# Neighbourhood attention on eight cores: whole 128-row value products over a padded last chunk, heads 896 columns apart, edge tiles transposed by two transfers

## Chip, cores and metric

The program runs on the 8 NeuronCores of one Trainium2 chip. Each core computes one batch element with the same instructions on its own data, and the cores exchange nothing. The metric is the device time in microseconds (us) of the slowest core.

## What is computed

A backbone of four layers over 2048 latent tokens (a grid of 32 rows of 64) and 256 context tokens, width 1024. Layers 0 and 2 mix tokens with a chunked, bidirectional gated linear attention (GLA), layers 1 and 3 with 2-D neighbourhood attention. Cut to the part that matters here:

```python
def one_row(inp):                       # na_latent: 16 heads, head width 64
    r, q_r = inp
    r_start = jnp.clip(r - kh // 2, 0, rows - kh)      # kh = 8 rows, kw = 16 columns
    k_g = k_band[:, :, band_idx]; v_g = v_band[:, :, band_idx]
    s_loc = jnp.einsum('bhqd,bhqkd->bhqk', q_r, k_g) + bias
    s_ctx = jnp.einsum('bhqd,bhcd->bhqc', q_r, kc)     # all 256 context keys
    p = jax.nn.softmax(jnp.concatenate([s_loc, s_ctx], -1).astype(jnp.float32), axis=-1)
    return (jnp.einsum('bhqk,bhqkd->bhqd', p[..., :kh * kw], v_g)
            + jnp.einsum('bhqc,bhcd->bhqd', p[..., kh * kw:], vc))
```

Then the heads are joined, multiplied by silu(g) and by `w_out`, and a gated residual and a layer norm follow. In layer 1 the context tokens attend too, over the context keys alone.

## The kernel before

**Tiles and passes.** An attention layer (`na`) goes over 8 passes p, one for each pair of heads (hp = 0, 1; a head has 64 of the 128 partitions of `UT` and `KT`). A pass goes over tiles of 128 queries, two grid rows each: 16 latent tiles, and in layer 1 the two context tiles after them. T is 18 in layer 1 and 16 in layer 3, and n = p * T + i numbers the tiles of a layer.

**Keys of a tile** (`na_tile`). The 12 middle tiles of a pass (i = 2 to 13) score 832 keys: 512 of eight rows, 256 of context, and 64 of a ninth row. Cut in chunks of 128 for the product with the values these are 7 chunks, of which the last has 64 rows only. The edge tiles (i = 0, 1, 14, 15) have 768 keys, 6 whole chunks. The context tiles (i = 16, 17) have 256 keys, 2 chunks. `na_w` is 128 times the number of chunks: 896, 768 or 256.

**One tile's way.** (1) TensorE scores it: L771, `UT` by `KT` over 64 rows of the array, both heads interleaved, into the two PSUM regions `S[0]` and `S[1]`; there is one region per head, so tile n+1 waits for `v_m(n, 1)`. (2) VectorE adds the bias table and takes the maximum, head by head, from PSUM into a buffer of a ring of three (`Sx_of`): L1301 for middle and context tiles, L1306 and L1310 for the edge tiles, whose table lies in pieces. The end of it is `v_m`. (3) ScalarE takes exp with the row sum, one head at a time, into the bf16 buffer `E_of(n)`, one of a ring of three (L1026). Head 1 starts `na_w` columns behind head 0. (4) SyncE (SP) waits for the second head's exp and transposes both heads with one DMA transpose (L1692) into `PT(n)`, one of a ring of four. (5) TensorE multiplies the chunks of `PT(n)` by `V` (L790): per head 7, 6 or 2 matmuls of 64 columns, accumulated in PSUM bank 6. (6) For every four tiles VectorE divides by the sum (L1276) and GpSimd multiplies by the gate (L1579); TensorE turns the result (L717).

**Padding.** Columns 832 to 896 behind each head's place in the three `E` buffers are set to zero once per layer (`g_pad`). The first 832 are written by exp for a middle tile.

**Order on TensorE.** Iteration n of the loop in `na` issues: the scores of tile n+1; one unit of projection for this pass or the next (L701 or L709, k, q, v or g); the value products of tile n-3; then, in some iterations, an extra unit: a `row` or `col` of the modulation (L528, L536; while there are any, in iterations with i % 4 of 2 or 3) and `u`, the turn of a group of four (L717, at i % 4 = 3, and at the start of a pass for the last groups). VectorE takes in iteration n the maximum of tile n+1, its part of the unit (`k`: L1248; `g`: L1255, behind a tanh of ScalarE, L998) and of the group.

**Waits on the transposes.** `d_pt(n)` is waited for by TensorE before the value products of tile n, and by ScalarE before exp of tile n+3, which writes the same `E` buffer. SP also issues table parts (L1708, middle tiles), modulation weights (L1622) and, behind the last tile, the loads of the output projection (L1737). The transposes of GLA are at L1666 and L1673.

Of the kernel before, what the change touches and what calls it, by code (L numbers as in the profile page):

```python
# [110 lines left out]
def build(H, counts):  # L111
# [129 lines left out]
    V = [carve(BF16, NT, 128)]  # L241
# [277 lines left out]
    def tensor_engine(e):  # L519
# [222 lines left out]
        def na(l):  # L742
            tiles, groups = na_tiles(l), na_groups(l)
            T, N = len(tiles), NP * len(tiles)
            main, extra, bank, before = na_ring(l)
            pe.wait_ge(v_id, 0)
            first = na_units(l, 0)
            for u in range(4, len(first)):
                hT_block(l, len(blocks) - 1)
                if u >= 8:  # L750
                    na_unit_free(l, first[u - 8])
                na_unit(l, first[u], ps[u % 8])
            for unit in first[-8:]:
                na_unit_free(l, unit)
            pe.wait_ge(v_k, l, 0, 2)
            pe.wait_ge(a_prj, l, *first[-1])
            for n in range(-1, N + 5):
                if n + 1 < N:
                    p, t = (n + 1) // T, tiles[(n + 1) % T]
                    if n >= 0:  # L760
                        pe.wait_ge(v_m, l, n, 1)
                    if n + 1 == p * T and p:
                        pe.wait_ge(v_k, l, p, 0)
                        if need(l):
                            pe.wait_ge(a_prj, l, "q", p, 0)
                    pe.wait_ge(v_k, l, p, key_block(t))
                    pe.wait_ge(a_prj, l, "q", p, query_block(t))
                    for j, (c0, key, m) in enumerate(na_tile(t)[0]):
                        for hp in range(2):
                            hs = slice(hp * 64, hp * 64 + 64)  # L770
                            ins = e.matmul(S[hp][:, c0:c0 + m], lhsT=UT[hs, p, tk(t)], rhs=KT[p % 2][hs, key:key + m], start=True, stop=True)  # L771
                            if j == len(na_tile(t)[0]) - 1:
                                ins.then_inc(*p_s(l, n + 1, hp))
                for unit in main.get(n, []):
                    na_unit_free(l, before.get(unit))
                    na_unit(l, unit, ps[bank[unit]])
                if 0 <= n - 3 < N:
                    p, i = (n - 3) // T, (n - 3) % T
                    chunks = na_tile(tiles[i])[2]
                    if i == 0:  # L780
                        pe.wait_ge(a_prj, l, "v", p, 0)
                    pe.wait_ge(a_prj, l, "v", p, key_block(tiles[i]))
                    if i % 4 == 0 and n - 3:
                        pe.wait_ge(v_o, l, *((p, i // 4 - 1) if i else (p - 1, len(groups) - 1)))
                    pe.wait_ge(d_pt[(n - 3) % 4], l, n - 3)
                    for hp in range(2):
                        w = hp * na_w(tiles[i])
                        o = (2 * (i % 4) + hp) * 64
                        for c, (c0, m, v) in enumerate(chunks):
                            ins = e.matmul(ps[6][:, o:o + 64], lhsT=PT(n - 3)[0:m, w + c * 128:w + (c + 1) * 128],  # L790
                                           rhs=V[p % 2][0:m, v, hp * 64:hp * 64 + 64], start=c == 0, stop=c == len(chunks) - 1)
                        ins.then_inc(*p_pv(l, n - 3, hp))
                for unit in extra.get(n, []):
                    if unit[0] != "sc1":
                        na_unit_free(l, before.get(unit))
                        na_unit(l, unit, ps[bank[unit]])
# [64 lines left out]
    def scalar_engine(e):  # L861
# [146 lines left out]
        def na(l):  # L1008
# [9 lines left out]
            for n in range(-1, N + 5):  # L1018
                for hp in range(2):
                    if n + 1 < N:  # L1020
                        cols = na_n(tiles[(n + 1) % T])
                        w = hp * na_w(tiles[(n + 1) % T])
                        act.wait_ge(v_m, l, n + 1, hp)
                        if n >= 2:
                            act.wait_ge(d_pt[(n - 2) % 4], l, n - 2)
                        e.activation(out=E_of(n + 1)[:, w:w + cols], in_=Sx_of(2 * n + 2 + hp)[:, 0:cols], func=AF.Exp, scale=-1.0,  # L1026
                                     bias=nm[:, (n + 1) % T, hp:hp + 1], accum_out=den[:, (n + 1) % T, hp:hp + 1]).then_inc(*a_e(l, n + 1, hp))
# [587 lines left out]
    def sync_engine(e):  # L1615
# [59 lines left out]
        def na(l):  # L1675
# [6 lines left out]
            for p in range(NP):  # L1682
                for i in range(T):
# [1 line left out]
                        sp.wait_ge(v_m, l, p * T - 1, 1)  # L1685
                        table_part(l, p + 1, (i - 2) // 6, (i - 2) // 2 % 3)
                    n = p * T + i
                    cols = 2 * na_w(tiles[i])
                    sp.wait_ge(a_e, l, n, 1)
                    if n >= 4:  # L1690
                        sp.wait_ge(p_pv, l, n - 4, 1)
                    e.dma_start_transpose(out=PT(n)[:, 0:cols].rearrange("p (a b) -> p a b", b=128),  # L1692
                                          in_=E_of(n)[:, 0:cols]).then_inc(*d_pt[n % 4](l, n, by=16))
                    for unit in extra.get(n - 1, []):
                        if unit[0] == "row":
                            ada(unit[1] + 2)
# [145 lines left out]
```

## Time and profile before

| | |
|---|---|
| median of 3 runs | 2293.63 us (2291.72 to 2397.97) |
| the profiled execution, its own time | 2292.65 us |
| its span on the slowest core, core 3 | 2290.7 us |
| spans of the eight cores | 2273.8 to 2290.7 us |
| mean granted TensorE clock of the cores | 0.938 to 0.949 |
| TensorE busy (matmul), core 3 | 1942.8 us, 85% |
| VectorE, ScalarE, GpSimd busy | 1482.8, 1513.2, 1059.3 us |
| attention of layer 1, first to last exp or transpose | about 618 to 1110 us |
| attention of layer 3 | about 1749 to 2191 us |

PE is TensorE's matmuls, PEld its weight loads, DVE VectorE, ACT ScalarE, POOL GpSimd, SPq the SyncE queue. Times in rows are us from the start of the span, durations us unless marked ns. "x14" is a run of 14 instructions shown as one; a matmul's duration runs past the start of the next, since they are pipelined. An arrow in brackets names the idle time ahead of the first instruction and who ended it.

### The profile page before, as it was taken

What the parts mean: (1) busy time and instruction counts of PE and PEld (TensorE: products, weight loads), DVE (VectorE), ACT (ScalarE), POOL (GpSimd) and SP (SyncE); (2) the same over time, 40 slices, a digit from 0 to 9 for tenths busy, and PEclk for the clock granted to TensorE, in tenths of its full rate; (3) what the DMA queues carried; (4) which work ended last, traced back from release to release, by engine and by line L of the source; (5) the groups of instructions that cost most, each with busy time, mean ns of one, the idle gap of its engine ahead of it and who ended that gap; (6) DMA issues with size and microseconds to landing.
All of it is one profiled execution on the core that took longest, in us unless ns stands there. A gap on an engine that the chain in (4) does not pass through costs nothing.

```text
span 2290.7 us, 60601 instructions; the slowest of 8 cores (2273.8 to 2290.7 us)
## 1 busy us (share of the span) xinstructions
PE 1942.8 (85%) x19536; PEld 1360.7 (59%) x19536; DVE 1482.8 (65%) x3512; ACT 1513.2 (66%) x3380; POOL 1059.3 (46%) x1131
## 2 busy tenths in 40 slices
PE   6878888779799999988797888888797999899874
PEld 4556666655466666666454666666455666666641
DVE  1356555658477777777583656566684777777765
ACT  2556676757677777776586666777486777777743
POOL 1146656569612222221495566566694222222249
PEclk9999989889999999999798989999799999999988
DMA  9653644266799999999964635443868999999965
GB/s 299 157 134 95 140 96 114 68 141 211 198 180 195 194 193 186 187 159 146 189 221 137 151 83 137 101 113 77 158 212 198 186 172 171 171 174 176 161 175 184
DMA packets 654773, 368.84 MB, mean 161 GB/s; under 512 B 558016, under 2 KB 599296, under 8 KB 654464
## 3 DMA queue, kind: packets, MB, share of 16 engines
q1 hardware_dynamic: 606992, 322.73, 65.8%
q0 software_dynamic: 45888, 37.97, 12.5%
q10 hardware_dynamic: 1584, 4.29, 0.6%
q8 instruction: 162, 2.65, 0.5%
q14 instruction: 147, 1.20, 0.2%
HBM read 215.12 MB, written 36.70 MB: 110 GB/s over the span
## 4 chain that ended last, share of the span: by engine, by line
PE 32%; issue 19%; DVE 15%; POOL 10%; DMA 10%; ACT 9%; SPq 4%; DVEq 1%; POOLq 0%; ACTq 0%
PE psum L701 6%; POOL arena L1603 5%; PE psum L709 5%; PE psum L771 4%; DVE t L1301 3%; DMA xt<-xt 3%; PE psum L790 3%; PE psum L609 3%; DVE t L1306 3%; PE psum L602 3%; PE psum L622 2%; DVE xt L1301 2%; DMA arena<-arena 2%; DVE arena L1231 2%; PE psum L817 1%
## 5 line engine op out<-in xcount | busy, mean ns | idle before, releaser
L1026 ACT ACTIVATE arena<-t,nm 128x832 bf16<-128x832 f32 (+2 forms) x273 | 260.8, 956 | 89.7 <-DVE nm L1310 46.6
L1567 POOL DMA_DIRECT2D arena<-na_w_in x192 | 104.8, 546 | 456.0 <-DVE nm L1301 296.9
L1301 DVE CUSTOM_DVE_ANT_0 t<-psum,arena 128x832 f32<-128x832 f32 (+1 forms) x272 | 263.1, 985 | 69.5 <-PE psum L771 61.1
L609 PE MATMUL psum<-arena,hT 128*128 128x256 bf16 x2304 | 276.7, 277 | 15.5 <-DVE gtb L1098 8.2
L709 PE MATMUL psum<-arena,hT 128*128 128x128 bf16 x4480 | 280.7, 222 | 0.0
L701 PE MATMUL psum<-hT,arena 128*128 128x512 bf16 (+1 forms) x1216 | 270.6, 369 | 9.1 <-ACT hT L1040 5.6
L817 PE MATMUL psum<-arena,UT 128*128 128x512 bf16 x1120 | 255.2, 387 | 26.6 <-DVE xt L1341 20.9
L709 PEld LDWEIGHTS psum<-arena,hT 128*128 128x128 bf16 x4480 | 257.8, 99 | 22.8 <-issue 9.6
L609 PEld LDWEIGHTS psum<-arena,hT 128*128 128x128 bf16 x2304 | 225.3, 99 | 51.2 <-issue 18.4
L817 PEld LDWEIGHTS psum<-arena,UT 128*128 128x128 bf16 x1120 | 110.2, 99 | 162.3 <-issue 43.1
L771 PE MATMUL psum<-arena,UT 64*128 64x256 bf16 (+4 forms) x1536 | 142.2, 284 | 74.8 <-DVE nm L1301 35.6
L701 PEld LDWEIGHTS psum<-hT,arena 128*128 128x128 bf16 x1216 | 109.8, 99 | 127.8 <-issue 22.3
L602 PE MATMUL psum<-hT,arena 128*128 128x512 bf16 (+1 forms) x640 | 157.7, 401 | 32.7 <-DVE arena L1231 19.2
L1603 POOL TENSOR_TENSOR arena<-arena,lnb 128x1024 f32<-128x1024 f32 x70 | 165.2, 2360 | 42.5 <-ACT arena L1066 42.5
L1579 POOL TENSOR_TENSOR arena<-arena 128x512 bf16<-128x512 f32 (+1 forms) x72 | 87.2, 1211 | 201.1 <-DVE arena L1276 201.1
L1605 POOL TENSOR_TENSOR arena<-arena,lnb 128x1024 f32<-128x1024 f32 x70 | 164.9, 2356 | 10.3 <-POOL arena L1603 0.4
L1231 DVE SCALAR_TENSOR_TENSOR arena<-arena,Dm,psum 128x256 f32<-128x256 f32 x272 | 121.2, 477 | 73.1 <-POOL arena L1510 46.8
L790 PE MATMUL psum<-arena 128*128 128x64 bf16 (+1 forms) x2640 | 158.2, 196 | 6.3 <-DVE arena L1276 6.0
L1301 DVE CUSTOM_DVE_ANT_0 xt<-psum,arena 128x832 f32<-128x832 f32 (+1 forms) x144 | 137.4, 954 | 34.0 <-PE psum L771 21.3
L790 PEld LDWEIGHTS psum<-arena 128*128 128x128 bf16 (+1 forms) x2640 | 128.2, 99 | 48.6 <-issue 7.8
L1437 POOL TENSOR_TENSOR arena<-arena 128x1024 f32<-128x1024 f32 (+1 forms) x40 | 85.4, 2134 | 137.0 <-DVE arena L1173 137.0
L1306 DVE CUSTOM_DVE_ANT_0 t<-psum,arena 128x512 f32<-128x512 f32 (+7 forms) x209 | 96.3, 503 | 66.9 <-PE psum L771 57.9
(145 smaller groups left out, 4072.5 us busy)
## 6 DMA issues: line engine op xcount, KB each, us to landing
adaW<-ada_w SPq DMA_DIRECT2D x81, 512.0 KB, 4.7
xs<-arena SPq DMA_DIRECT2D x54, 512.0 KB, 3.2
xt<-xs SPq DMA_DIRECT2D x34, 512.0 KB, 4.7
lnb<-rope SPq DMA_DIRECT2D x32, 512.0 KB, 5.9
xt<-xt SPq DMA_DIRECT2D x128, 128.0 KB, 4.5
arena<-na_w_in POOLq DMA_DIRECT2D x192, 64.0 KB, 4.4
arena<-natab SPq DMA_DIRECT2D x64, 176.0 KB, 4.0
arena<-xs SPq DMA_DIRECT2D x18, 512.0 KB, 4.4
```

The lines of the kernel that those rows point to most:

```text
L602: ins = e.matmul(pb[:, 0:n], lhsT=Wqk[:, j, k, :], rhs=hT[:, k, a:a + n], start=k == 0, stop=k == KC - 1)
L609: ins = e.matmul(pb[:, i * 256:(i + 1) * 256], lhsT=hT[:, k, tk(t)], rhs=W[:, k, :], start=k == 0, stop=k == KC - 1)
L701: ins = e.matmul(ps_u[:, 0:n], lhsT=Wp(w, p)[:, k, :], rhs=hT[:, k, a:a + n], start=k == 0, stop=k == KC - 1)
L709: ins = e.matmul(ps_u[:, i * 128:(i + 1) * 128], lhsT=hT[:, k, tk(t)], rhs=Wp(w, p)[:, k, :], start=k == 0, stop=k == KC - 1)
L771: ins = e.matmul(S[hp][:, c0:c0 + m], lhsT=UT[hs, p, tk(t)], rhs=KT[p % 2][hs, key:key + m], start=True, stop=True)
L790: ins = e.matmul(ps[6][:, o:o + 64], lhsT=PT(n - 3)[0:m, w + c * 128:w + (c + 1) * 128], rhs=V[p % 2][0:m, v, hp * 64:hp * 64 + 64], start ...
L817: ins = e.matmul(ps[2 * (ti % 2) + nh][:, :], lhsT=UT[:, k, tk(t)], rhs=wout[k][:, nh * 512:(nh + 1) * 512], start=k == 0, stop=k == KC - 1)
L1026: e.activation(out=E_of(n + 1)[:, w:w + cols], in_=Sx_of(2 * n + 2 + hp)[:, 0:cols], func=AF.Exp, scale=-1.0, bias=nm[:, (n + 1) % T, hp:h ...
L1231: e.scalar_tensor_tensor(out=Z[:, x, c % 2, :], in0=Z[:, x, (c - 1) % 2, :], scalar=Dm[:, x, t:t + 1], in1=kv, op0=ALU.mult, op1=ALU.add). ...
L1301: e.tensor_tensor_reduce(out=Sx_of(k)[:, c0:c0 + m], in0=S[hp][:, c0:c0 + m], in1=tab[:, 2 * (p % 2) + hp, tc:tc + m], scale=-1.0, scalar= ...
L1306: e.tensor_tensor_reduce(out=Sx_of(k)[:, c0:c0 + m], in0=S[hp][:, c0:c0 + m], in1=tab[:, 2 * (p % 2) + hp, tc:tc + m], scale=-1.0, scalar= ...
L1603: e.tensor_tensor(out=xo[ti % 3], in0=xh[ti % 4], in1=lnb[:, 0, :], op=ALU.mult).then_inc(*g_x(l, ti, 0))
```

## The change

Three edits. The value products of every tile contract all 128 rows of every chunk, the middle tiles' last one too: its lower 64 rows are the transposed zero padding. For the padding to stay zero, the second head stands at column 896 in `E` and `PT` whatever the tile (for middle tiles it stood there before). And since the heads of an edge or context tile then no longer lie side by side, their transpose is issued as two, one for each head, on the same semaphore; middle tiles keep one. In numbers: 192 middle tiles in the two layers, with two short matmuls each; 64 edge tiles and 16 context tiles with a second transfer. The blocks of 128 x 128 that are transposed are as many as before (14, 12 or 4 per tile), and no engine gets or loses a compute instruction.

```diff
--- before.py
+++ after.py
@@ -784,11 +784,11 @@
                         pe.wait_ge(v_o, l, *((p, i // 4 - 1) if i else (p - 1, len(groups) - 1)))
                     pe.wait_ge(d_pt[(n - 3) % 4], l, n - 3)
                     for hp in range(2):
-                        w = hp * na_w(tiles[i])
+                        w = hp * 896
                         o = (2 * (i % 4) + hp) * 64
                         for c, (c0, m, v) in enumerate(chunks):
-                            ins = e.matmul(ps[6][:, o:o + 64], lhsT=PT(n - 3)[0:m, w + c * 128:w + (c + 1) * 128],
-                                           rhs=V[p % 2][0:m, v, hp * 64:hp * 64 + 64], start=c == 0, stop=c == len(chunks) - 1)
+                            ins = e.matmul(ps[6][:, o:o + 64], lhsT=PT(n - 3)[:, w + c * 128:w + (c + 1) * 128],
+                                           rhs=V[p % 2][:, v, hp * 64:hp * 64 + 64], start=c == 0, stop=c == len(chunks) - 1)
                         ins.then_inc(*p_pv(l, n - 3, hp))
                 for unit in extra.get(n, []):
                     if unit[0] != "sc1":
@@ -1019,7 +1019,7 @@
                 for hp in range(2):
                     if n + 1 < N:
                         cols = na_n(tiles[(n + 1) % T])
-                        w = hp * na_w(tiles[(n + 1) % T])
+                        w = hp * 896
                         act.wait_ge(v_m, l, n + 1, hp)
                         if n >= 2:
                             act.wait_ge(d_pt[(n - 2) % 4], l, n - 2)
@@ -1685,12 +1685,13 @@
                         sp.wait_ge(v_m, l, p * T - 1, 1)
                         table_part(l, p + 1, (i - 2) // 6, (i - 2) // 2 % 3)
                     n = p * T + i
-                    cols = 2 * na_w(tiles[i])
+                    w = na_w(tiles[i])
                     sp.wait_ge(a_e, l, n, 1)
                     if n >= 4:
                         sp.wait_ge(p_pv, l, n - 4, 1)
-                    e.dma_start_transpose(out=PT(n)[:, 0:cols].rearrange("p (a b) -> p a b", b=128),
-                                          in_=E_of(n)[:, 0:cols]).then_inc(*d_pt[n % 4](l, n, by=16))
+                    for a, b in [(0, 2 * 896)] if w == 896 else [(0, w), (896, 896 + w)]:
+                        e.dma_start_transpose(out=PT(n)[:, a:b].rearrange("p (a b) -> p a b", b=128),
+                                              in_=E_of(n)[:, a:b]).then_inc(*d_pt[n % 4](l, n, by=16))
                     for unit in extra.get(n - 1, []):
                         if unit[0] == "row":
                             ada(unit[1] + 2)
```

## Rows read from the trace of the kernel before

**Rows 1.** The page, section 1: busy us, share of the span, instructions, core 3.
```profile
PE 1942.8 (85%) x19536; PEld 1360.7 (59%) x19536; DVE 1482.8 (65%) x3512; ACT 1513.2 (66%) x3380; POOL 1059.3 (46%) x1131
```

**Rows 2.** Busy us by stretch, layer 1: PE, PEld, DVE, ACT, POOL, PEclk, DMA share, GB/s.
```profile
820.00:880.00 60.00, 55.21 (x755) 39.98 (x752) 44.37 (x123) 43.37 (x94) 14.02 (x21) 1.00 1.10 192
```

**Rows 3.** Chain of work that ended last, 886 to 890 us: start, us, what.
```profile
886.22 0.72 PE psum L790 x14
...
889.19 0.72 PE psum L790 x14
```

**Rows 4.** Groups by shape: line, operation, shapes, count, busy us, mean ns, idle before.
```profile
L790 PE MATMUL psum<-arena 128*128 128x64 bf16 x2352 | 129.5, 196 | 6.3 <-DVE arena L1276 6.0 <-issue 0.2
...
L790 PE MATMUL psum<-arena 64*128 64x64 bf16 x288 | 57.8, 201 | 0.0
```

**Rows 5.** Timeline of PE, fifth pass of layer 1: start, us, what, idle before.
```profile
879.80 0.51 PE L790 MATMUL psum<-arena 128*128 128x64 bf16 x12
880.15 0.28 PE L717 MATMUL psum<-identb,arena 128*128 128x128 bf16 x2
...
883.80 0.53 PE L771 MATMUL psum<-arena,UT 64*128 64x512 bf16 x6 [0.15 <-DVE nm L1301]
...
886.06 0.88 PE L790 MATMUL psum<-arena 128*128 128x64 bf16 x14
886.75 0.55 PE L771 MATMUL psum<-arena,UT 64*128 64x512 bf16 x6
...
889.02 0.88 PE L790 MATMUL psum<-arena,lnb 128*128 128x64 bf16 x14
889.84 0.38 PE L536 MATMUL psum<-cstb,arow 128*128 128x2 f32 x2
...
894.09 0.53 PE L771 MATMUL psum<-arena,UT 64*128 64x512 bf16 x6
...
907.38 0.53 PE L771 MATMUL psum<-arena,UT 64*128 64x512 bf16 x6
908.65 1.89 PE L701 MATMUL psum<-hT,arena 128*128 128x512 bf16 x8 [0.74 <-ACT arena L991]
...
925.11 0.50 PE L771 MATMUL psum<-arena,UT 64*128 64x256 bf16 x6
```

**Rows 6.** Timeline of DVE, same pass: the reads that end a tile's maximum.
```profile
886.42 0.08 DVE L1301 DVE_READ_ACCUMULATOR2_ANT nm<- 128x1 f32 x1
...
892.93 0.08 DVE L1301 DVE_READ_ACCUMULATOR2_ANT nm<- 128x1 f32 x1
...
906.16 0.09 DVE L1301 DVE_READ_ACCUMULATOR2_ANT nm<- 128x1 f32 x1
...
923.54 0.08 DVE L1301 DVE_READ_ACCUMULATOR2_ANT nm<- 128x1 f32 x1
```

**Rows 7.** Waits of ACT in layer 1, 618 to 1110 us: total us, times, longest.
```profile
ACT arena L1026 <- DMA arena<-arena: 15.4, 14, 2.0
```

**Rows 8.** SP's transposes of line 1692: ns min/median/max, first and last start; landing in us.
```profile
L1692 SPq DMA_TRANSPOSE arena<-arena x136: 1173/2145/7008, 620.6 to 2185.2; - x136
...
DMA to landing us min/median/max: 2.4/5.5/10.8
```

**Rows 9.** SP's transposes of line 1673, 128 x 512 or less, the GLA layers: same columns.
```profile
L1673 SPq DMA_TRANSPOSE arena<-arena x80: 1152/1180/2017, 95.6 to 1619.9; - x80
```

**Rows 10.** Timeline of SP: context and edge tile; start and end of layer 3's attention.
```profile
922.11 1.17 SPq L1692 DMA_TRANSPOSE arena<-arena  x1
...
925.59 1.18 SPq L1692 DMA_TRANSPOSE arena<-xt  x1
...
1752.07 10.25 SPq L1692 DMA_TRANSPOSE arena<-arena  x2
...
2188.96 1.44 SPq L1692 DMA_TRANSPOSE lnb<-arena  x1
```

**Rows 11.** Timeline of PE, layer 3: a pass's first scores; value products of the last tile.
```profile
2024.99 0.50 PE L771 MATMUL psum<-arena,UT 64*128 64x256 bf16 x6 [0.44 <-DVE arena L1248]
...
2192.80 0.80 PE L790 MATMUL psum<-arena,lnb 128*128 128x64 bf16 x12
```

## Prediction

> **What bounds the kernel now.** I read the page first, then stretches of the attention layers, the chain of waits, the matmuls of the value product by shape, and last two timelines of the same 60 us side by side, TensorE's and VectorE's. The page gives TensorE 85% of the span [rows 1], and inside attention 55.21 of 60 us at a granted clock of 1.00, with VectorE at 44.37 and the DMA engines shown as full, 1.10 [rows 2]. The chain agrees: for tile after tile it stays on TensorE, and the value product L790 is 0.72 us of it each time [rows 3]. Read alone, that says every nanosecond off L790 is won. The two timelines say less. The scores at 883.80 start after 0.15 us in which TensorE stood idle for VectorE's maximum [rows 5]: what comes ahead of them can get shorter for nothing. This 0.15 is the shortest way from the end of a maximum to the next scores. At 894.09 it is the other way: VectorE had ended at 892.93 + 0.08 = 893.01, and 1.08 us passed until TensorE got to the scores [rows 5, 6]. The chain runs through TensorE in both places, because VectorE is there only 0.15 us short of it. So the change is priced tile by tile by this gap: what it has over 0.15 us can be won.
>
> **What the short chunk costs.** A run of 12 whole matmuls, an edge tile's, takes 0.51 us and one matmul lasts 0.196 [rows 4, 5]: 0.31 over 11 steps, 0.029 each. A middle tile's 14, two of them short, take 0.88 [rows 5]: 0.88 - 0.20 = 0.68 over 13 steps, where 13 x 0.029 = 0.38 would do. The 0.30 lie at three changes between whole and 64-row matmuls (into the first short one, out of it, into the second), 0.10 each. The duration of the short matmul itself is no longer, 201 ns against 196 [rows 4]; it is the change that costs, not the rows. The fourth change depends on what follows. A whole-array unit: the last short one starts at 889.02 + 0.68 = 889.70 and L536 at 889.84, 0.14 later, where behind an edge tile it is 0.03 (880.12 to 880.15) [rows 5]: 0.10 more is saved. The next scores, which are 64-row matmuls: they start 0.01 after the last short one now (886.74 to 886.75) [rows 5], without a change; afterwards they pay one, about 0.11. So 0.40 us are saved where an extra unit follows and 0.19 where the scores do.
>
> The order in `na` says how often: of the 12 middle products in a pass 6 have an extra unit behind them while modulation units last (six passes of layer 1, two of layer 3) and 3 in the others: 48 + 24 = 72 of 192. TensorE's own saving is 72 x 0.40 + 120 x 0.19 = 28.8 + 22.8 = 51.6 us. The Trainium skill, TensorEngine Tiling (Array Packing), Key Properties, states that a change of tiling mode drains TensorE. Taken strictly, the next matmul would start when the last one ends, 0.196 us after its start, a loss of 0.167 a change and 86 us in all; the trace has 0.13 from start to start, a loss of 0.10, and I go by the trace.
>
> **What of it is won.** In the fifth pass of layer 1, product by product: the scores at 886.75 come 0.25 after VectorE's 886.50, so 0.10 is won. Those behind 889.84 come at the 0.15 gap like 883.80's, nothing. At 894.09 the 0.40 is won whole (1.08 - 0.15 = 0.93 is there). The next three have gaps near it, together 0.1. At 907.38 the gap is 1.13 (VectorE ended 906.25) [rows 5, 6]: 0.40, and 0.19 for the scores behind it. Two edge tiles at the 0.15 gap give nothing. The two context tiles keep VectorE briefly, and TensorE is late by over 1 us (923.54 + 0.08 to 925.11 is 1.49) [rows 5, 6]: 0.40 and 0.19. Sum 1.8 us a pass, 14 us in eight. Layer 3 has no context tiles; the product of tile 11 stands in front of a pass's first scores, and these wait for the cast of k, 0.44 us idle at 2024.99 [rows 11], so about 0.4 less, 1.4 a pass, 11 us. Together 25 us, half of what TensorE saves.
>
> Part is lost again to the transposes. Exp of tile n+3 waits for the transpose of tile n, and the queue is full in the middle of a pass: such waits are 15.4 us in 14 cases for one pair of buffers in layer 1 alone [rows 7], and behind 907.38 TensorE itself stands 0.74 us for ScalarE, L701 at 908.65 [rows 5], late through an exp that waited for its buffer. About 1.0 of the 1.8 us of a pass lies at these middle tiles; the transfers move as many bytes as before, so a faster TensorE runs into them. I take half of that as lost: 0.5 x 16 = 8 us, and keep 17. The ends of this term are 0 and all 16.
>
> **What the second transposes cost.** 80 more issues on SP. The shortest issue of a 128 x 1792 transpose is 1173 ns, of one of 512 columns or less 1152 [rows 8, 9]: the size hardly counts, the instruction does. So a tile with two has 1.17 us more on SP, 94 us in all, and if the queue behind is full up to the median 2.1 us each [rows 8], 172 us. What hides it: there SP is idle, the issues at 922.11 and 925.59 take 1.17 and 1.18 and start 3.5 us apart [rows 10]; behind each are queued at most a modulation load and the next tile's transpose. The landing, 5.5 us after the issue in the median [rows 8], moves to about 6.7. Exp of tile n+3 asks for it three tiles on: layer 1 has 144 tiles in 492 us, 3.42 each, so 10.3 us from exp to exp, and about 8 from the issue. The product of tile n comes a tile later still. Six tiles with two issues stand in a row in layer 1 (i = 14 to 17, 0, 1), four in layer 3; 6 x (1.2 + 1.2) = 14 us in 6 x 3.42 = 21 us, so SP keeps up. Without cover each costs 1.17. It is bare at the ends. At the start of layer 3 two transposes take 10.25 us to issue behind the table loads [rows 10], and the fourth tile's exp waits for the first. At the end of layer 3 the last product starts at 2192.80, right on its transpose, issued 2188.96 [rows 10, 11]. With one such end in layer 1 and the doubled tile 14, whose issue is behind a full queue, that is 4 us (0 to 10).
>
> The Trainium skill, DMA: Bandwidth & Descriptors, Rules for kernel authors, says to coalesce small transfers into one large one. By that rule this edit is a plain loss; here the trace has 1.15 to 1.17 us an issue and idle time of SP around it.
>
> **The rest.** The values' rows 64 to 127 of the ninth row's tile are in the same projection block as the upper rows, so no wait is added. Zeroing is unchanged. A first head 896 columns wide costs exp nothing: it writes as many columns. The clock is already 1.00 [rows 2], so nothing comes from there. All these at nothing.
>
> **Sum.** -25 + 8 + 4 = -13 us on 2292.65 of the profiled execution, 2279.6; that execution is 1 us below the median, 2293.63, so for the median I say 2280.6.
>
> **Rivals.**
> - *The chain is right, TensorE paces all tiles.* For it: TensorE busy 55.21 of 60 us, and the chain [rows 2, 3]. Then 51.6 us come off, with the 4 us of cost 2246. Against it: the 0.15 gaps [rows 5, 6]. Chance 0.08.
> - *Nothing comes through.* TensorE's earlier work is taken back whole by the transposes: the exps wait for DMA longer, -25 + 25, and the cost at the ends is small: 2288 to 2298. For it: the DMA share of 1.10 and the waits [rows 2, 7]. Chance 0.14.
> - *SP becomes the bound at the edge tiles, slower than before.* With a full queue the second issue takes 2.1 us, not 1.17, so an edge tile holds SP for 4.2 us, over the 3.42 of a tile. It decides once the two issues and a modulation load together pass that; the landing is then late by what piles up, and exp three tiles on waits. In six tiles 6 x 0.8 = 4.8 us pile up, and the cover is 8 - 6.7 = 1.3, so 3.5 a pass come through, 28 us in eight and less in layer 3: 2281 + 28 to 50. Were each issue bare, 80 x 1.17 = 94 us, less 17, 2371. I put the case at 2309 to 2331 and give it 0.12 in all, 0.03 of it beyond 2339.
> - *The change doesn't do what it says:* the gaps of 0.10 stay because they come with the semaphore increment of a head and not with the short matmul. Against it: the 12 matmuls of an edge tile carry the same increment within 0.51 us [rows 5]. Chance 0.03, and then +4, 2297.
> - *The forecast*, 2262 to 2288: 0.63.
>
> **Range.** 2257 to 2304 leaves out most of the first rival and most of the third, under 2 in 10. About 2%, 46 us, is what a measurement here can tell from no change. Faster by more needs under 2248: 0.05. Slower by more, over 2339: 0.03. Within: 0.92.
>
> **What the profile after would show.** A middle tile's 14 value matmuls in 0.57 to 0.58 us instead of 0.88, and no 64-row form at L790. Scores behind them 0.1 later than the last value matmul, never 0.01. The gap at 894.09's place down from 1.08 to about 0.7, the 0.15 gaps unchanged, and more of TensorE's idle time put down to VectorE: its busy time falls, its waits grow. 352 transposes at the changed line, two per edge tile, each at 1.2 us or more. Waits of exp on DMA a little longer. I am wrong if the transposes of edge tiles start later and later after their exp (third rival), or if the period of the tiles with a 0.15 gap falls (first).

## The result, and the profile after

| | before | after |
|---|---|---|
| median of 20 runs each | 2294.34 us | 2285.53 us |
| ratio | | 0.9962, 95% 0.9949 to 0.9975 |
| TensorE busy, slowest core | 1942.8 us | 1897.5 us |
| VectorE, ScalarE busy | 1482.8, 1513.2 us | 1484.7, 1505.9 us |
| attention of layer 1 | 491.2 us | 489.3 us |
| attention of layer 3 | 436.4 us | 429.2 us |

The change takes 8.7 us off, 5.7 to 11.7 by the interval. That is less than the 2% that were taken as "no change", and a sixth of what TensorE itself no longer does in the attention (52 us, below). The last two rows are worked out from the traces: from the first to the last start of a run of scores (L771) in a layer, the median of the eight cores of one execution. They are used below too, because the GLA work between the two attention layers takes 632 to 646 us from core to core and from run to run, which blurs the whole time more than these 9 us. In some executions the cores of one die run at a lower granted clock; ratios leave these out, as do single times that are compared below, so that a median far above its ratio (e4, e9) holds such executions.

The page of the kernel after, slowest core (core 4), section 1, and the group of the scores: line, operation, count, busy us, mean ns, idle before it by releaser.

```profile
PE 1897.5 (83%) x19536; PEld 1333.9 (58%) x19536; DVE 1484.7 (65%) x3512; ACT 1505.9 (66%) x3380; POOL 1058.9 (46%) x1131
...
L771 PE MATMUL psum<-arena,UT 64*128 64x256 bf16 (+4 forms) x1536 | 141.5, 285 | 104.1 <-DVE nm L1301 47.8
```

TensorE is busy 45.3 us less than in [rows 1], which compares two different cores. Inside the two attention layers, where the change is, its busy time is 841.3 us before and 789.1 after by the median of the eight cores, 52 less, and its idle time 87.1 and 127.5 us, 40 more; both are worked out from the traces. Of the 40 some 27 are waits for VectorE's maximum (L1301 and L1310, 69 us before and 96 after, mean of the cores), 11 of them at the edge tiles. On this core they are 23.4 us in 33 waits of layer 1 for L1301,

```profile
PE psum L771 <- DVE nm L1310: 27.4, 29, 3.1
PE psum L771 <- DVE nm L1301: 23.4, 33, 2.4
```

where the slowest core of the kernel before has 16.0 us in 25 (and 24.0 in the row of L1310). The same 60 us as in [rows 2], columns as there, show TensorE 3.1 us less busy, VectorE and ScalarE as busy as before, and the DMA engines as full:

```profile
820.00:880.00 60.00, 52.13 (x760) 38.10 (x757) 44.45 (x123) 43.45 (x94) 14.11 (x21) 1.00 1.11 192
```

The timeline of TensorE in the fifth pass of layer 1, which answers to [rows 5]: start, us, what, idle before.

```profile
883.72 0.53 PE L771 MATMUL psum<-arena,UT 64*128 64x512 bf16 x6 [0.15 <-DVE nm L1301]
...
885.98 0.57 PE L790 MATMUL psum<-arena 128*128 128x64 bf16 x14
886.57 0.53 PE L771 MATMUL psum<-arena,UT 64*128 64x512 bf16 x6
...
888.83 0.57 PE L790 MATMUL psum<-arena,lnb 128*128 128x64 bf16 x14
889.24 0.36 PE L536 MATMUL psum<-cstb,arow 128*128 128x2 f32 x2
890.08 0.53 PE L771 MATMUL psum<-arena,UT 64*128 64x512 bf16 x6 [0.48 <-DVE nm L1301]
...
892.28 0.57 PE L790 MATMUL psum<-arena 128*128 128x64 bf16 x14
892.78 0.64 PE L528 MATMUL psum<-adaW,ccp 128*32 128x128 f32 x16
...
893.69 0.53 PE L771 MATMUL psum<-arena,UT 64*128 64x512 bf16 x6
...
906.59 0.53 PE L771 MATMUL psum<-arena,UT 64*128 64x512 bf16 x6
907.76 1.89 PE L701 MATMUL psum<-hT,arena 128*128 128x512 bf16 x8 [0.65 <-ACT arena L991]
909.48 0.57 PE L790 MATMUL psum<-arena 128*128 128x64 bf16 x14
909.99 0.50 PE L771 MATMUL psum<-arena,UT 64*128 64x512 bf16 x4
...
923.72 0.50 PE L771 MATMUL psum<-arena,UT 64*128 64x256 bf16 x6 [0.22 <-ACT UT L986]
```

And VectorE's reads that end a maximum there, as in [rows 6]:

```profile
886.34 0.08 DVE L1301 DVE_READ_ACCUMULATOR2_ANT nm<- 128x1 f32 x1
...
889.85 0.08 DVE L1301 DVE_READ_ACCUMULATOR2_ANT nm<- 128x1 f32 x1
...
892.84 0.08 DVE L1301 DVE_READ_ACCUMULATOR2_ANT nm<- 128x1 f32 x1
...
909.22 0.08 DVE L1301 DVE_READ_ACCUMULATOR2_ANT nm<- 128x1 f32 x1
```

Product by product: 14 matmuls take 0.57 us instead of 0.88. Where scores follow and nothing else holds them (VectorE had ended at 909.30), they start 0.51 after the start of the product (909.48 to 909.99), where [rows 5] has 0.69 (886.06 to 886.75). Those at 886.57 are held by VectorE: 886.57 - 886.42 = 0.15, the shortest gap there is, so they win 0.10, as forecast. But they don't keep it: the scores at 890.08 again start 0.15 after VectorE's end (889.93), only 6.36 us after 883.72, where it was 6.37 (883.80 to 890.17 in the trace before). At 893.69, the place of 894.09, the gap to VectorE's end is 893.69 - 892.92 = 0.77, down from 1.08. From the first scores of this pass to those of the next are 60.30 us (863.42 to 923.72), where it was 61.61 (863.50 to 925.11).

This core's pass is a good one. Scores to scores, the median of the cores by pass, us, worked out from the traces:

| pass | 1 | 2 | 3 | 4 | 5 | 6 | 7 | 8 |
|---|---|---|---|---|---|---|---|---|
| layer 1 before | 62.5 | 62.1 | 61.7 | 61.8 | 61.5 | 61.8 | 60.1 | 58.7 |
| layer 1 after | 61.6 | 61.7 | 61.7 | 61.5 | 60.4 | 61.6 | 59.7 | 59.0 |
| layer 3 before | 58.6 | 57.4 | 54.3 | 53.6 | 54.3 | 53.5 | 53.9 | 51.4 |
| layer 3 after | 56.9 | 56.0 | 53.6 | 53.2 | 52.6 | 52.5 | 53.5 | 50.1 |

Layer 3 gives about 1 us a pass, layer 1 about 0.3. In layer 1 part of the saving goes into ScalarE's waits for a transpose, which answer to [rows 7] (total us, times, longest), and in two exps of its timeline:

```profile
ACT arena L1026 <- DMA arena<-arena: 21.4, 20, 2.1
ACT xt L1026 <- DMA arena<-xt: 10.2, 8, 2.9
ACT arena L1026 <- DMA lnb<-arena: 6.8, 6, 2.1
ACT xt L1026 <- DMA lnb<-xt: 5.5, 4, 1.7
```

```profile
902.18 0.99 ACT L1026 ACTIVATE xt<-t,nm 128x832 bf16<-128x832 f32 x1 [1.19 <-DMA arena<-xt]
...
906.05 0.99 ACT L1026 ACTIVATE arena<-t,nm 128x832 bf16<-128x832 f32 x1 [1.34 <-DMA arena<-arena]
...
907.04 0.58 ACT L991 ACTIVATE arena<-psum 128x512 bf16<-128x512 f32 x1
```

These are 43.9 us; the same four rows before add up to 31.7, 15.4 of them in [rows 7]. In layer 3 they rose from 21.6 to 29.4. The slowest cores show the rise larger than it is: over all buffers, the median of the cores went from 34.7 to 39.3 us in layer 1 and from 25.1 to 30.5 in layer 3 (41.9 and 30.9 in e4, the same kernel again). The second exp above holds up the copy L991 behind it on ScalarE, and TensorE's L701 at 907.76 waits 0.65 us for that copy.

One more thing grew that no step of the prediction had: short stretches in which TensorE's clock is granted at its lower level, 1.2 GHz, in the middle of the attention. One of them, layer 1 on this core: ScalarE, TensorE, and the window's row.

```profile
645.74 0.99 ACT L1026 ACTIVATE xt<-t,nm 128x832 bf16<-128x832 f32 x1 [2.91 <-DMA arena<-xt]
...
646.73 0.57 ACT L986 ACTIVATE UT<-psum 128x512 bf16<-128x512 f32 x1
```

```profile
647.55 3.17 PE L701 MATMUL psum<-hT,arena 128*128 128x512 bf16 x8 [2.18 <-ACT UT L986]
650.52 0.95 PE L790 MATMUL psum<-arena 128*128 128x64 bf16 x14
651.40 0.53 PE L771 MATMUL psum<-arena,UT 64*128 64x512 bf16 x6
```

```profile
648.20:651.60 3.40, 3.40 (x22) 1.64 (x22) 0.69 (x1) 2.77 (x7) 0.00 (x0) 0.53 1.33 205
```

Exp waits 2.91 us for a transpose, the copy L986 stands behind it, TensorE idles 2.18 us for that copy, and then works 3.4 us at half its clock: L701 takes 3.17 us instead of 1.90 and the value product 0.95 instead of 0.57, another 1.6 us. Counted over the middles of both layers (25 us after the first scores to 30 us before the last), the mean of the eight cores is 0.5 such stretches, 1.7 us, before and 1.7 stretches, 5.6 us, after.

SyncE's queue over context and edge tiles, and at the end of layer 3, as in [rows 10]; "x2" is the two transposes of a tile:

```profile
914.94 3.11 SPq L1693 DMA_TRANSPOSE arena<-xt  x2
...
921.80 2.46 SPq L1693 DMA_TRANSPOSE arena<-arena  x2
```

```profile
2179.70 2.54 SPq L1693 DMA_TRANSPOSE lnb<-arena  x2
```

```profile
2183.92 0.80 PE L790 MATMUL psum<-arena,lnb 128*128 128x64 bf16 x12 [0.80 <-DMA lnb<-arena]
```

Two take 2.46 to 3.11 us where a tile lasts about 3.4: SyncE keeps up, with little room. These are pairs at the quieter tiles. At tile 14 of layer 1, whose issues stand behind the full queue, the median pair takes 3.4 us and the longest 4.8, where one transfer took 2.6 in the median (all cores, worked out from the traces). At the end the last product starts 4.22 us after the issue began, against 3.84 (2188.96 to 2192.80 in [rows 10, 11]): 0.4 us, not 1.17, and the same to 0.05 us on all eight cores. The changed line's rows of the profile:

```profile
L1693 SPq DMA_TRANSPOSE arena<-arena x176: 1167/1849/5258, 618.3 to 2177.2; - x176
...
DMA to landing us min/median/max: 2.3/5.1/9.4
```

The median of 5.1 under the 5.5 of [rows 8] doesn't mean that the weights of an edge tile arrive earlier: it counts each half from its own issue. From a tile's first issue to its last landing, the median of all cores and passes in layer 1, us, worked out from the traces:

| tile of a pass | 14 | 15 | 16 | 17 | 0 | 1 |
|---|---|---|---|---|---|---|
| before | 5.9 | 4.2 | 2.8 | 3.6 | 3.7 | 3.9 |
| after | 6.2 | 4.8 | 4.5 | 5.2 | 5.0 | 5.4 |

So the doubled tiles land up to 1.7 us later in layer 1. In layer 3 tiles 0 and 1 went from 3.7 and 3.8 to 5.1 and 5.7, tiles 14 and 15 from 4.5 and 4.0 to 5.2 and 5.1.

### The profile page after: what moved, and what is told of

It reads as the page before. It is cut to its first block, busy times and chain, and to the rows that moved or that the text cites. A ratio compares the mean times of both kernels' runs of the same rounds, so it can differ in the third digit from the quotient of the medians.

```text
span 2283.2 us, 60681 instructions; the slowest of 8 cores (2258.4 to 2283.2 us)
## 1 busy us (share of the span) xinstructions
PE 1897.5 (83%) x19536; PEld 1333.9 (58%) x19536; DVE 1484.7 (65%) x3512; ACT 1505.9 (66%) x3380; POOL 1058.9 (46%) x1131
## 4 chain that ended last, share of the span: by engine, by line
PE 26%; issue 19%; DVE 16%; POOL 11%; DMA 9%; ACT 9%; SPq 8%; DVEq 1%; POOLq 0%; ACTq 0%
POOL arena L1603 5%; PE psum L701 5%; DVE t L1301 4%; PE psum L709 4%; PE psum L602 3%; PE psum L609 3%; PE psum L771 3%; DMA xt<-xt 3%; SPq L1693 3%; DVE t L1306 2%; PE psum L622 2%; DVE xt L1301 2%; DVE arena L1231 2%; SPq L1784 2%; SPq L1666 2%
## 5 line engine op out<-in xcount | busy, mean ns | idle before, releaser
L1301 DVE CUSTOM_DVE_ANT_0 t<-psum,arena 128x832 f32<-128x832 f32 (+1 forms) x272 | 263.1, 985 | 61.3 <-PE psum L771 58.7
L701 PE MATMUL psum<-hT,arena 128*128 128x512 bf16 (+1 forms) x1216 | 273.8, 372 | 16.9 <-ACT UT L986 7.8
L771 PE MATMUL psum<-arena,UT 64*128 64x256 bf16 (+4 forms) x1536 | 141.5, 285 | 104.1 <-DVE nm L1301 47.8
L701 PEld LDWEIGHTS psum<-hT,arena 128*128 128x128 bf16 x1216 | 110.6, 99 | 137.9 <-issue 34.4
L1301 DVE CUSTOM_DVE_ANT_0 xt<-psum,arena 128x832 f32<-128x832 f32 (+1 forms) x144 | 137.3, 954 | 29.5 <-PE psum L771 25.1
L771 PEld LDWEIGHTS psum<-arena,UT 64*128 64x128 bf16 x1536 | 62.0, 94 | 155.8 <-issue 124.2
L1510 POOL TENSOR_SCALAR arena<-arena,Dm 128x256 bf16<-128x256 f32 x136 | 126.2, 941 | 28.7 <-DVE arena L1231 25.9
```

Of the source, the lines that this page charges most:

```text
L701: ins = e.matmul(ps_u[:, 0:n], lhsT=Wp(w, p)[:, k, :], rhs=hT[:, k, a:a + n], start=k == 0, stop=k == KC - 1)
L1301: e.tensor_tensor_reduce(out=Sx_of(k)[:, c0:c0 + m], in0=S[hp][:, c0:c0 + m], in1=tab[:, 2 * (p % 2) + hp, tc:tc + m], scale=-1.0, scalar= ...
```

## The experiments

Two questions: what each of the two halves of the change is worth, and why 52 us of TensorE's work bring 9. The theory is the gap theory of the prediction with the queue added: in most tiles VectorE is only 0.15 us from being the later one, and the transposes are a third resource that is full. The rivals: TensorE's time never mattered here, or the second transposes eat the gain. Ratios are to the kernel before, run beside it on the same chip.

### One half of the change at a time

**e1, the rows alone.** Heads and transposes stay as before; the lower rows of the last chunk are then what earlier edge tiles left, so the values of middle tiles come out different. No time depends on it.

```diff
-lhsT=PT(n - 3)[0:m, w + c * 128:w + (c + 1) * 128],
-rhs=V[p % 2][0:m, v, hp * 64:hp * 64 + 64], ...
+lhsT=PT(n - 3)[:, w + c * 128:w + (c + 1) * 128],
+rhs=V[p % 2][:, v, hp * 64:hp * 64 + 64], ...
```

> The first edit alone: all value products contract 128 rows, heads and transposes as before (a middle tile's padding is then partly what an edge tile left, so the middle tiles' outputs are off by it; the work is the same). My theory, that the changes of array mode were the gain and the second transposes a small loss: about 12 us under before (ratio 0.995), 3 to 4 us better than the whole change, each 14-matmul product 0.30 us shorter. Rival A, that the split costs nothing: the same 9 us as the whole change (0.996). Rival B, that the split is the real brake: 20 us or more under before (0.991).

Measured: 2285.02 us, ratio 0.9944 (0.9922 to 0.9965).

**e2, the second transposes alone.** Value products and head distance as before; an edge or context tile's transpose goes out as two halves.

```diff
-e.dma_start_transpose(out=PT(n)[:, 0:cols]..., in_=E_of(n)[:, 0:cols])
+for a, b in [(0, cols)] if cols == 2 * 896 else [(0, cols // 2), (cols // 2, cols)]:
+    e.dma_start_transpose(out=PT(n)[:, a:b]..., in_=E_of(n)[:, a:b])
```

> The split alone: edge and context tiles transposed by two transfers, one per head, heads where they were before, matmuls as before. My theory: 3 to 5 us slower than before (1.002), all at the ends of the layers and at the first doubled tile after the full queue. Rival A: no difference (1.000). Rival B: 12 us slower or more (1.005).

Measured: 2300.00 us, ratio 1.0000 (0.9977 to 1.0024). Its transposes in the profile, each half counted from its own issue; tile by tile they land as late as in the kernel after (4.4 to 5.9 us in layer 1):

```profile
L1693 SPq DMA_TRANSPOSE arena<-arena x176: 1152/1693/4572, 622.1 to 2199.4; - x176
...
DMA to landing us min/median/max: 2.3/4.8/8.5
```

**e3, the change with one transfer per edge tile,** from the first column to the end of the second head, the gap between the heads transposed with it (the zeroed padding starts at column 768 of a head instead of 832).

```diff
-for a, b in [(0, 2 * 896)] if w == 896 else [(0, w), (896, 896 + w)]:
+for a, b in [(0, 896 + w)]:
```

> The whole change, but every tile keeps one transfer, over the gap between the heads: 13 blocks of 128x128 instead of 12 for an edge tile, 9 instead of 4 for a context tile, one issue each; the zeroed columns start at 768. If the issue is what costs, this is 2 to 4 us faster than the whole change (0.994 to 0.995 of before). If the blocks moved are what costs, the 64 + 80 extra blocks make it as slow as the whole change or slower (0.996 to 0.998).

Measured: 2283.42 us, ratio 0.9937 (0.9918 to 0.9955).

**e4, the change itself once more** on this chip, as the yardstick.

> The changed kernel again, on the same chip as the three parts, for comparison: 0.996 of before.

Measured: median 2303.44 us of six executions, the three that count 2280.32 to 2281.67 us, ratio 0.9925 (0.9898 to 0.9951).

What follows. The attention layers by the traces, layer 1 + layer 3, us: before 491.2 + 436.4 = 927.6; e1 488.1 + 430.6 = 918.7; e2 492.2 + 438.5 = 930.7; e3 486.6 + 432.5 = 919.1; e4 488.7 + 429.6 = 918.3; the kernel after 489.3 + 429.2 = 918.5. Four kernels with whole rows lie within 1 us of each other, 9 us under the kernel before, whether their edge tiles have one transfer or two. So the rows bring the whole gain, and the second transposes cost nothing that can be seen beside them; by themselves (e2) they read +3 us in the attention (two of its cores had a granted clock of 0.81 for some 50 us at the start of layer 1, so this is an upper reading; the other six give about 1.5), which the whole time, uncertain by 5 us either way, neither confirms nor refutes. The rival in which they eat the gain is out.

### The queue relieved

**e5 and e6** halve every transpose of the kernel before and of the kernel after: only the first head is transposed, and the second head's product reads the first one's weights. TensorE, VectorE and ScalarE do as much as before.

```diff
 e5, to before:
-w = hp * na_w(tiles[i])
+w = 0
+cols = cols // 2
 e6, to after:
-w = hp * 896
+w = 0
-for a, b in [(0, 2 * 896)] if w == 896 else [(0, w), (896, 896 + w)]:
+for a, b in [(0, w)]:
```

> The kernel before with half the transposing: only the first head's columns are transposed (7, 6 or 2 blocks) and both heads' value products read them, so the second head's output is the product with the first head's weights. It takes the pressure off the DMA queue. My theory: exp's waits on DMA (15.4 + 10.3 + 4.0 + 2.0 us in layer 1, 21.6 in layer 3 before) go to under 5 us a layer; the whole is 10 to 20 us faster than before, about 2280. Rival (the queue is never on the path): 2294.

> The changed kernel with the same halving, one transfer for every tile. It is to be read against e5: if the transposes took back what TensorE saved, then without their pressure the change is worth 20 to 25 us, so about 22 us under e5. If the gain was lost elsewhere, the distance stays at the 9 us of the full kernels; if TensorE paced all tiles, it is 45 us or more.

Measured: e5 2283.19 us, 0.9934 (0.9912 to 0.9956); e6 2259.72 us, 0.9827 (0.9786 to 0.9867). 0.0107 of 2297 us are 25 us between the two (22 between the medians of the executions that count), 19.1 in the attention: 9.2 in layer 1, 9.9 in layer 3. The window of [rows 2] in e5, then in e6:

```profile
820.00:880.00 60.00, 55.85 (x772) 40.12 (x770) 43.92 (x123) 44.55 (x96) 14.53 (x21) 1.00 0.84 133
```

```profile
820.00:880.00 60.00, 52.62 (x775) 38.99 (x782) 44.98 (x126) 44.84 (x98) 14.54 (x21) 1.00 0.81 137
```

The DMA share is down from 1.10 to 0.84 and 0.81, and exp no longer waits for transposes: no such wait in layer 1 of e5's slowest core, one in this pair of buffers of e6's,

```profile
ACT arena L1026 <- DMA arena<-arena: 1.0, 1, 1.0
```

The same edit of TensorE's work is worth 9 us with the queue full and 19 with it relieved: the queue took the other 10. e6 has no second transfers either, but these are not in the 10, since e1 and e3 have none and gain no more than the change.

### VectorE relieved

**e7 and e8** shorten VectorE's maximum of a middle tile from 832 columns to 576, before and after.

```diff
 c0, tc, m = pieces[0]
+m = 576 if m == 832 else m
```

> The kernel before with VectorE's work on a middle tile shortened: bias and maximum over 576 of the 832 columns (exp then reads older values in the rest, so middle outputs are off). 0.27 us less per head, 0.53 per middle tile, 102 us of VectorE over 192 tiles. If VectorE is what paces the tiles with the 0.15 us gap: faster than before by 20 to 40 us, and TensorE becomes the bound there. If TensorE paces them: no more than 5 us.

> The changed kernel with the same shortening, against e7. With VectorE out of the way TensorE paces the middle tiles, so the change should be worth more than in the full kernels: 20 us or more under e7 by my theory, unless the DMA queue takes it back (then 5 to 10). A rival in which VectorE never mattered: 9 us, as in the full kernels.

Measured: e7 2282.13 us, 0.9919 (0.9893 to 0.9944); e8 2280.88 us, 0.9912 (0.9882 to 0.9942). By its ratio e7 is 19 us under the kernel before, 12 in the attention, just short of the 20 to 40 that were expected if VectorE paces the tiles with the 0.15 gap and above the 5 if TensorE does. Between e7 and e8 there are 1.3 us in the medians and 4.8 in the attention. Relief of VectorE alone should have let more of TensorE's saving through, 20 us or more: that missed, and what came is what was put for the case that the queue takes it back (5 to 10). The window of [rows 2] in e7 says that VectorE has room now, and the waits of ScalarE in layer 1 of e7 and e8 say who has none:

```profile
820.00:880.00 60.00, 55.88 (x772) 40.21 (x772) 38.52 (x123) 43.71 (x97) 13.92 (x21) 1.00 1.11 193
```

```profile
ACT arena L1026 <- DMA arena<-arena: 30.8, 22, 3.2
ACT xt L1026 <- DMA arena<-xt: 12.3, 8, 2.7
```

```profile
ACT arena L1026 <- DMA arena<-arena: 21.6, 16, 2.3
ACT xt L1026 <- DMA arena<-xt: 19.1, 13, 3.1
```

With the smaller pairs of buffers these are 57.7 us in e7 and 54.6 in e8, where the kernel before has 31.7; by the median of the cores 49.3 and 54.6, where it has 34.7. In e8 they reach TensorE: its waits in layer 1 for the copy of k, behind the exps on ScalarE, are

```profile
PE psum L701 <- ACT UT L986: 14.0, 6, 3.9
```

against 2.0 us in the kernel before. With both engines faster, the queue sets the pace. And it does so through the clock too. One such place in e8: an exp waits for a transpose, the tanh L998 stands behind it on ScalarE, VectorE's L1255 waits 3.32 us for that tanh and holds up the maxima behind it. So TensorE waited 3.80 us, and then took 3.27 us for what takes it 1.96 at full clock:

```profile
845.12 0.94 ACT L1026 ACTIVATE xt<-t,nm 128x768 bf16<-128x768 f32 x1 [2.17 <-DMA arena<-xt]
```

```profile
846.80 0.69 DVE L1255 SCALAR_TENSOR_TENSOR arena<-arena,psum 128x512 f32<-128x512 f32 x1 [3.32 <-ACT arena L998]
```

```profile
850.36 0.40 PE L771 MATMUL psum<-arena,UT 64*128 64x256 bf16 x2 [3.80 <-DVE nm L1311]
850.69 3.27 PE L709 MATMUL psum<-arena,hT 128*128 128x128 bf16 x32
```

Counted as above, e7 has 7.7 us at the lower level in the middles of the two layers and e8 20.9. TensorE does half its work in such a stretch, so the 13 us more are an estimated 6.6 us of its time, nearly half of the 14 by which the pair stays short of the 19.1 of e5 and e6. In e5, e6, e9 and e10, with the queue relieved, there is no such stretch in these middles on any core.

### Both relieved

**e9 and e10** join the two edits: e9 is e5's and e7's on the kernel before, e10 is e6's and e8's on the kernel after.

> The kernel before with both reliefs: half the transposing (both heads' value products read the first head's weights) and the maximum of middle tiles over 576 of 832 columns. Neither the DMA queue nor VectorE should then pace the middle tiles, only TensorE. My theory: 25 to 40 us faster than before (0.983 to 0.989), and less than 10 us of waits of exp on DMA.

> The changed kernel with both reliefs, against e9. With TensorE pacing the middle tiles, nearly all that it saves (51 us by the count of array changes) should show: 35 to 50 us under e9. If the distance stays near that of e5 to e6 (24 us), something other than VectorE's maximum and the queue holds the tiles.

Measured: one execution of e9 counts, 2258.52 us, 35 under the kernel before; of e10 three, 2214.95 to 2219.12 us, ratio 0.9665 (0.9643 to 0.9687). The spans of the profiled executions are 2256.4 and 2213.2 us, 43 apart; the attention is 471.4 + 416.1 = 887.5 against 454.1 + 399.4 = 853.5, so 34. One window of each:

```profile
820.00:880.00 60.00, 56.79 (x793) 41.06 (x790) 39.09 (x127) 44.95 (x97) 14.62 (x22) 1.00 0.76 134
```

```profile
820.00:880.00 60.00, 55.40 (x812) 40.10 (x811) 40.88 (x131) 46.18 (x101) 14.98 (x22) 1.00 0.90 144
```

Here TensorE stays at 55.4 of 60 us after the change too and does more matmuls in them (812 against 793): it sets the pace in most tiles, and two thirds of its saving come through. Half of what stays out lies at the edge tiles, whose maximum the reliefs leave as it was: TensorE's busy time in the attention falls by 54 us from e9 to e10 and its idle time rises from 55 to 76, 10 of it in waits for that maximum (33 to 44 us). The four pairs side by side, attention in us:

| | queue full | queue halved |
|---|---|---|
| VectorE full | 927.6 to 918.5: -9.1 | 917.3 to 898.2: -19.1 |
| VectorE short | 915.3 to 910.5: -4.8 | 887.5 to 853.5: -34.0 |

The rival in which TensorE's time doesn't matter falls by the right column. Each number is the median of eight cores of one execution. With the queue halved the cores of a run lie within 1 to 6 us of each other, so the steps to 19 and 34 are no noise. With the queue full they lie 7 to 14 us apart (904.7 to 918.7 in e8), though the change came out alike twice (918.5 and 918.3, e4). So -4.8 and -9.1 can't be told apart with safety; what is shown is that relieving VectorE alone lets no more through.

### Table loads out of the middle of the pass

The queue is fullest in the middle tiles, where SyncE also loads parts of the next pass's tables. **e11** is the change with these loads at other tiles, **e12** is e3 with the same.

```diff
-if i in (2, 4, 6, 8, 10, 12) and 1 <= p < NP - 1:
+early = (0, 1, 2, 3, 13, 14)
+if i in early and 1 <= p < NP - 1:
-    table_part(l, p + 1, (i - 2) // 6, (i - 2) // 2 % 3)
+    table_part(l, p + 1, early.index(i) // 3, early.index(i) % 3)
```

> A trial at a better kernel: the changed kernel, with the six table parts of a pass issued at tiles 0 to 3, 13 and 14 and no longer at 2 to 12, out of the stretch where exp waits for transposes. If the loads between the transposes are what makes them late: 4 to 8 us faster than the changed kernel (0.993 of before). If the queue is full of the transposes themselves and of the weights: no difference, or a little slower, since the edge tiles now carry both the second transfers and the tables.

> The same move on the version with one transfer over the gap. If SP's issues at the edge tiles are the obstacle in e11, this one is 2 to 4 us faster than e11 (0.991 to 0.993 of before); otherwise equal to it.

Measured: e11 2287.44 us, 0.9989 (0.9961 to 1.0017), attention 489.8 + 432.5 = 922.3; e12 2288.01 us, 0.9964 (0.9950 to 0.9978), 489.1 + 434.1 = 923.2. Both are some 4 us behind the kernels with the loads where they were. In layer 3 exp's waits for transposes did fall (median of the cores 30.5 us in the kernel after, 23.2 in e11, 24.5 in e12), in layer 1 they hardly moved (39.3, 40.1, 37.8), and yet layer 3 is 2 to 3 us longer than in the kernel after and in e3; where that went was not traced. The attempt to better the change failed. Of the complete kernels e3 has the lowest median, but its interval overlaps that of the change, and I don't call it better.

## Why the prediction was right, and where its terms were off

The forecast was 2280.6 us and "within 2%"; measured are 2285.53 us here (-8.7) and a ratio of 0.9925, -17 us, for the same kernel in e4. The attention lengths agree in both (-9.1 and -9.3); the forecast was -13, made of +4, +8 and -25.

- **The matmuls.** 14 products in 0.57 us, no 64-row form left at L790, unheld scores 0.14 after the last value matmul (909.48 + 0.57 - 0.20 = 909.85 to 909.99): as forecast. So are the 0.18 us where scores follow that nothing else holds (0.51 against 0.69, forecast 0.19) and the 0.41 where L536 follows (889.84 - 889.02 = 0.82 before, 889.24 - 888.83 = 0.41 after). Wrong in size is the 0.40 for a third of the extra units, 24 of 72 (three in a pass while modulation units last): behind L528 it is 0.31 (893.69 - 890.08 = 3.61, was 3.92 in the trace before). L528 has another form itself, 128x32, and starts 0.50 after the product where L536 starts 0.41 after. Together they are 2 us of the 51.6. TensorE's busy time inside the attention fell by 52 us by the median of the cores. The Trainium skill, TensorEngine Tiling (Array Packing), Key Properties, says that a change of tiling mode drains the engine. The traces don't agree with a full drain, which the prediction estimated at 86 us: they have 0.10 a change, before and after.
- **What of it is won: 25 forecast.** The rule was right, to count only what lies over the 0.15 us to VectorE's end; the 0.15 gaps stood as they were. In the pass that was worked through, 1.8 was forecast and 1.3 came: the 0.10 at 886.57 was taken back by VectorE, the two 0.40 at 894.09 and 907.38 were 0.31 each, the three tiles between 0.1 as forecast, and the rest of the pass gave 0.60 instead of 0.78. With the queue out of the way (e5, e6) it came to 9.2 + 9.9 = 19.1 us in the two layers, where 14 + 11 was forecast. By the whole times it is 25, but the attention is the surer reading. So the term was some 6 us too large, all but 1 of it in layer 1. That step failed in size: gaps that were read in one pass of one core, with a 0.40 that a third of the units don't have, were multiplied by eight.
- **What the queue takes back: 8 forecast, 0 to 16.** It is 19.1 - 9.1 = 10. By layer it is not the half that was assumed: in layer 1 7.3 of 9.2 are taken, in layer 3 2.7 of 9.9. The traces show the loss at TensorE: its waits for ScalarE's copies, held up behind late exps, rose from 5.2 to 11.9 us in layer 1 and from 1.6 to 3.7 in layer 3 (median of the cores; 0.8 to 2.6 and 0.8 to 0.8 in e5 and e6). Why the late exps of layer 1 reach TensorE so much more often the runs don't settle. Nor do they tell whether it is the transfers' bytes or SyncE's time in issuing them that binds: halving the transposes relieves both. Part of it acts through the clock, below.
- **The second transposes: 4 forecast, 0 to 10.** 0 to 3, and nothing to be seen in the change. At the end of layer 3 it was 0.4 us where 1.17 was put; the first head's transfer can run while the second is being issued. At the end of layer 1 nothing was bare: before the change the last product starts 5.5 us after its issue, with the landing at 3.6. The landing of the doubled tiles did move by the 1.2 that was put (0.3 to 1.9, 1.2 in the mean), but from 2.8 to 4.2 us at most of these tiles and not from the 5.5 of all tiles, so the cover was larger than reckoned. That they hide beside SyncE's idle time was right, with less room at tile 14. And the 1173 ns that the prediction gives to a transpose of 128 x 1792 are a context tile's: in all cores the shortest issue is 1.15 us for 2 blocks of 128 x 128, 1.17 for 4, 1.19 for 6, 1.27 for 12 and 1.29 for 14. The reading that the size hardly counts stands.
- **The clock: forecast at nothing, since it was 1.00.** That step had only looked for a gain. The stretches at the lower level grew from 1.7 to 5.6 us a core in the middles (to 3.5 in e4), 1 to 2 us of TensorE's time, and they are part of the 10 that the queue takes.
- **The rivals.** That TensorE paces all tiles (2246) needs both other limits gone: e10 is near it, and there 34 of 51.6 us come through. That nothing comes through (2288 to 2298) describes layer 1 nearly and layer 3 not at all. SyncE as the bound at edge tiles (2309 to 2331) did not come: an issue takes 2.1 us only behind a full queue, which of the doubled tiles is tile 14 of layer 1 alone (3.4 us a pair), and all other pairs take 2.5 to 2.9 in the median, under the 3.42 of a tile. That the gaps stay at the short matmul's place is refuted by the 0.57.
- The sum came out near because errors partly cancelled: 6 us too much won and 2 too little for the queue, against up to 4 too much for the second transposes.

## What to carry to other kernels

Price a saving tile by tile by how far the next engine's end lies behind, not by the engine that the chain of waits names: 52 us off an engine that is 85% busy brought 9, because two others stood close behind it. Where three resources are near the limit, the pairs of a cross (the same edit with each of the others relieved, and with both) say in numbers who holds the gain back; relieving one alone can let nothing more through, as with VectorE here. And a median over all transfers of a line says little about a few of them: follow a tile from its first issue to its last landing. And a reading of 1.00 for TensorE's clock is no promise: an edit that makes the engine wait longer can lower it. Zero rows in a contraction can be cheaper than a shorter contraction: 0.10 us for each change between the two forms, none for the rows.

## What was not expected of the hardware

A change from a whole-array matmul to one in the 128x32 form costs TensorE about as much as the one to the 64-row form: L528 starts 0.50 us after the start of a product of 14, L536 0.41. An issue of a transpose took SyncE at least 1.15 us for 2 blocks of 128x128 and 1.29 for 14, so seven times the size costs 0.14 us. In e5 and e6, with 7 blocks, the median issue of a middle tile is 1.22 us, where 14 blocks in a full queue take 2.2. And the clock fell to 1.2 GHz for 3.4 us after idle stretches of 2 to 4 us of TensorE in the middle of an otherwise busy attention layer, in the two cases shown.
